# One decoder layer on eight cores: where norms are squared and summed, when strands of work are due, and which engine copies values

## The diff under test

The squares of the mixer's norm for B0 and B1 go into the large work buffer R, after block A1 has finished with it, and no longer into hM and yM. Two norms, F1A0 (the first of the program) and ZB1 (the last), have their sum matmuls issued as each square comes, and no longer after the last one. The very first gate and up products are issued together, tile by tile, by the new function `both`. The feed-forward strand yields at the modelled landing time of its next slab. The copies of the attention's values from PSUM go from VectorE to ScalarE. The strand of the sample's attention moves ahead of those of B0 and B1 in the list.

```diff
@@ -362,6 +363,10 @@
     def finish(self): pass
 
 
+ONE_BY_ONE = ("F1A0", "ZB1")
+FIRST = (("f1", "A"), 0, 0, "A0")
+
+
 class TensorProgram(Program):
     def slab(self, w):
         i, n, dst = w
@@ -383,8 +388,24 @@
             ins = self.e.matmul(out, l, r, start=(i == 0), stop=(i == len(pairs) - 1))
         return ins
 
+    def both(self, F, t, fl, b, w, slot, uslot, nid):
+        C, e, W, f0 = self.C, self.e, BLK[b][1], FCOL[b]
+        self.slab(w)
+        pg, pu = self.room(slot), self.room(uslot)
+        m = w[2][:, :].rearrange("p (s k c) -> p s k c", s=2, k=8)
+        for k in range(8):
+            if k % 2 == 0:
+                e.wait_ge(*self.ev("h", nid, k // 2))
+            one = e.matmul(pg[:, 0:W], m[:, 0, k, :], C.hF[:, k, f0:f0 + W], start=(k == 0), stop=(k == 7))
+            if k == 7:
+                one.then_inc(*self.filled(slot, "gfull", F, t, fl, b))
+            two = e.matmul(pu[:, 0:W], m[:, 1, k, :], C.hF[:, k, f0:f0 + W], start=(k == 0), stop=(k == 7))
+        two.then_inc(*self.filled(uslot, "gu", F, t, fl, b))
+
     def gate(self, F, t, fl, b, w, slot, ti, nid, first):
         C, e, W, f0 = self.C, self.e, BLK[b][1], FCOL[b]
+        if (F, t, fl, b) == FIRST:
+            return
         if first:
             self.slab(w)
         ps = self.room(slot)
@@ -414,10 +437,16 @@
             ps = self.room(slot)
             self.group(ps[:, 0:W], [(C.onesm[:], pair_of(sq, W, i)) for i in range(4)]).then_inc(*self.filled(slot, "sum", nid))
             return
+        ps = self.room(slot)
+        sb = sq[:, 0:4 * W].bitcast(BF16).rearrange("p (c t) -> p c t", c=8)
+        if nid in ONE_BY_ONE:
+            for c in range(8):
+                e.wait_ge(*self.ev("sq", nid, c))
+                ins = e.matmul(ps[:, 0:W], C.onesm[:], sb[:, c, :], start=(c == 0), stop=(c == 7))
+            ins.then_inc(*self.filled(slot, "sum", nid))
+            return
         e.wait_ge(*self.ev("sq", nid, 6))
         e.wait_ge(*self.ev("sq", nid, 7))
-        ps = self.room(slot)
-        sb = sq[:, 0:4 * W].bitcast(BF16).rearrange("p (c t) -> p c t", c=8)
         self.group(ps[:, 0:W], [(C.onesm[:], sb[:, c, :]) for c in range(8)]).then_inc(*self.filled(slot, "sum", nid))
 
     def mem_sum(self, slot):
@@ -824,6 +853,14 @@
                                bias=C.nmx[k][:, i:i + 1], accum_out=C.den[k][:, i:i + 1])
             if i % 2 == 1:
                 ins.then_inc(*self.taken(slots[i // 2], "ex", ai, i // 2))
+
+    def values(self, ai, p, b, h, slots, yfr):
+        C, e = self.C, self.e
+        for f in yfr:
+            e.wait_ge(*self.ev(*f))
+        for dc in range(2):
+            e.wait_ge(*self.full(slots[dc]))
+            e.copy(C.yM8[:, 2 * h + dc, :], C.psb[slots[dc][0]][:, :]).then_inc(*self.taken(slots[dc], "o", b, h, dc))
 
     def turn(self, ai, k, p, slot, free):
         C, e = self.C, self.e
@@ -1130,14 +1167,6 @@
             ins = e.tensor_scalar(C.Pn[k][:, i * 256:(i + 1) * 256], C.P[k][:, i * 256:(i + 1) * 256], C.rec[k][:, i:i + 1], None, ALU.mult)
         ins.then_inc(*self.up("pn", "pn", ai))
 
-    def values(self, ai, p, b, h, slots, yfr):
-        C, e = self.C, self.e
-        for f in yfr:
-            e.wait_ge(*self.ev(*f))
-        for dc in range(2):
-            e.wait_ge(*self.full(slots[dc]))
-            e.tensor_copy(C.yM8[:, 2 * h + dc, :], C.psb[slots[dc][0]][:, :]).then_inc(*self.taken(slots[dc], "o", b, h, dc))
-
     def out_s(self, ai, slots):
         C, e = self.C, self.e
         for i in range(2):
@@ -1294,15 +1323,21 @@
                 ready = max(ready, K.when(("h", nid_of(fid, b), 3)) - 1.0)
             free = K.when(ti[1]) if ti[1] else 0.0
             tt_user[t_] = ("a", F, t, fl, b)
+            together = (F, t, fl, b) == FIRST
+            if together:
+                u = K.take()
+                E.both(F, t, fl, b, w, g, u, nid_of(fid, b))
+                K.pe(8 * W, max(ready, 0.0))
             E.gate(F, t, fl, b, w, g, ti, nid_of(fid, b), first)
             end = K.pe(8 * W, max(ready, 0.0))
             end = K.dve(0.154 + W / 960.0, K.act(0.17 + W * 0.00083, max(end, free), "tanh"))
             K.give(g, end)
             if b != "S":
                 yield 0.0
-            u = K.take()
+            if not together:
+                u = K.take()
             E.up_proj(F, t, fl, b, w, u, g, ti)
-            end = K.dve(0.154 + W / 960.0, max(K.pe(8 * W), end))
+            end = K.dve(0.154 + W / 960.0, max(K.P if together else K.pe(8 * W), end))
             K.t["a", F, t, fl, b] = K.give(u, end)
 
         def down(t, nf, d, b, w, first):
@@ -1319,6 +1354,7 @@
             ws = []
             for fl in range(head):
                 ws.append(slab(C.W[fid + "gu"][f0 + fl]))
+                yield land(ws[fl])
                 for b in front:
                     for s in hidden(t, fl, b, ws[fl], b == blocks[0]):
                         yield s
@@ -1330,6 +1366,8 @@
                     yield s
             for fl in range(nf):
                 w = ws[fl] if fl < head else slab(C.W[fid + "gu"][f0 + fl])
+                if F != ("f1", "A") or t < 2:
+                    yield land(w)
                 for b in back if fl < head else blocks:
                     for s in hidden(t, fl, b, w, b == blocks[0]):
                         yield s
@@ -1344,6 +1382,7 @@
             if t < 2:
                 for dp in range(4):
                     w = slab(C.W[fid + "d"][4 * t + dp], 2 * nf * 128)
+                    yield max(land(w), K.when(("a", F, t, nf - 1, blocks[0])))
                     for b in blocks:
                         for half in range(2):
                             down(t, nf, 2 * dp + half, b, w, b == blocks[0] and half == 0)
@@ -1354,6 +1393,8 @@
             else:
                 ws = [slab(C.W[fid + "d"][4 * t + dp], 2 * nf * 128) for dp in range(4)]
                 order = ["S", "B0", "B1"] if F == ("f2", "B") else blocks
+                if F != ("f1", "A"):
+                    yield max(land(ws[0]), K.when(("a", F, t, nf - 1, order[0])))
                 for b in order:
                     for d in range(8):
                         down(t, nf, d, b, ws[d // 2], b == order[0] and d % 2 == 0)
@@ -1478,15 +1519,17 @@
     def stats_m(b):
 
         nid = "M" + b
-        buf, other = ("hM", "B0") if b[1] == "0" else ("yM", "B1")
-        if b[0] == "A":
-            for s in until(("hF", "f1", other)):
+        buf = {"A0": "hM", "A1": "yM"}.get(b)
+        if buf is not None:
+            for s in until(("hF", "f1", "B" + b[1])):
                 yield s
+            sq, fr = (C.hM if buf == "hM" else C.yM), list(at[buf])
         else:
-            for s in until(("hF", "f2", "A" + b[1]), ("sum", "F2A1")):
+            for s in until(("Rfree", "A1")):
                 yield s
-        sq = C.hM if buf == "hM" else C.yM
-        for s in tiles(nid, b, sq, ("f1", b[0]), list(at[buf])):
+            off = 2048 * int(b[1])
+            sq, fr = C.R[:, off:off + 2048], list(at["R"])
+        for s in tiles(nid, b, sq, ("f1", b[0]), fr):
             yield s
         yield squared(nid)
         summed(nid, b, sq, buf)
@@ -1494,7 +1537,7 @@
 
     def mixer(b):
         nid = "M" + b
-        for s in until(("sum", nid), ("sum", "M" + b[0] + "1"), *([("q", b[0] + "0")] if b[1] == "1" else [])):
+        for s in until(("sum", nid), ("sum", "M" + b[0] + "1"), *([("q", b[0] + "0")] if b[1] == "1" else []), *([("sum", "F2A1")] if b == "B0" else [])):
             yield s
         products(nid, 1, b, lambda c: C.hM8[:, c, :], list(at["hM"]))
         for s in until(*({"A1": [("Rfree", "S"), ("Rfree", "A0"), ("yfree", "A0")], "B1": [("Rfree", "B0"), ("yfree", "B0")]}.get(b, []))):
@@ -1502,7 +1545,7 @@
         ws, cb, ti, sl = {}, {}, {}, {}
         ws[4] = slab(C.W["win"][4])
         yield max(begun(nid), land(ws[4]))
-        rfr, yfr = list(at["R"]) + ([("sy",)] if b == "A1" else []), list(at["yM"])
+        rfr, yfr = list(at["R"]) + {"A1": [("sy",)], "B0": [("sum", "MB1")]}.get(b, []), list(at["yM"])
 
         def proj(cc):
             j = cc // 2
@@ -1692,8 +1735,8 @@
                     vs[h] = (K.take(), K.take())
                     E.values(ais[h], turned(b, k), b, h, vs[h], yfr if h == 0 else [])
                     end = K.pe(2048, K.when(("pt", h)))
-                    K.give(vs[h][0], K.dve(0.69, end))
-                    K.t["o", h] = K.give(vs[h][1], K.dve(0.69))
+                    K.give(vs[h][0], K.act(0.61, end))
+                    K.t["o", h] = K.give(vs[h][1], K.act(0.61))
             if t >= 8 and before is not None:
                 next(before, None)
             yield due
@@ -1953,7 +1996,7 @@
 
     opening()
     ffns = main()
-    live = [[0.0, i, g] for i, g in enumerate((early(), blocks_a(), mixer_s(), blocks_a1(), stats_b(), blocks_b0(), blocks_b1(), sample(), ffns))]
```

(2 more changed lines are left out.)

## The computation

```python
def layer_forward(x, ...):                                  # x: 2176 positions x 1024
    x = x + 0.5 * swiglu(rmsnorm(x, ffn1_norm), ...)         # 1024 -> 2 x 2816 -> 1024
    h = rmsnorm(x, mix_norm)
    u_lru, gate, u_pool = split(h @ w_in, 3)                 # 1024 -> 512 + 512 + 512
    y_lru = gelu(gate) * rglru(causal_conv(u_lru))           # scan along positions
    y_pool = pool_scale * block_diag(trailing_means(u_pool) - u_pool)
    x = x + concat(y_lru, y_pool) @ w_out
    x = x + cross_attend(rmsnorm(x, xattn_norm), mem_k, mem_v, wq, wo)   # 4 heads, 256 memory tokens
    x = x + 0.5 * swiglu(rmsnorm(x, ffn2_norm), ...)
    return x
# rmsnorm(x, g) = x * rsqrt(mean(x * x) + 1e-6) * g; a last rmsnorm follows the layer
```

## Baseline

| | before |
|---|---|
| median time of the kernel | 1436.04 us |
| the profiled execution | 1437.07 us |
| its span on the slowest core (core 6) | 1435.5 us |
| spans of the eight cores | 1428.5 to 1435.5 us |
| TensorE (PE) busy | 1366.7 us, 95% |
| VectorE (DVE) busy | 844.7 us, 59% |
| ScalarE (ACT) busy | 507.5 us, 35% |
| GpSimd (POOL) busy | 143.5 us, 10% |
| chain that ended last | 88% PE, 4% DVE, 4% DMA, 2% issue, 2% ACT |

### Profiler output for the unedited kernel

One profiled execution on the slowest core, in us unless ns is written; L12 is line 12 of the kernel. 1 busy time (PEld: TensorE's weight loads), 2 busy tenths in 40 slices (PEclk: granted clock), 3 DMA queues, 4 the chain that ended last, 5 costly groups with the idle time before them and its releaser, 6 DMA issues.

```text
span 1435.5 us, 23245 instructions; the slowest of 8 cores (1428.5 to 1435.5 us)
## 1 busy us (share of the span) xinstructions
PE 1366.7 (95%) x7553; PEld 681.7 (47%) x7696; DVE 844.7 (59%) x1580; ACT 507.5 (35%) x957; POOL 143.5 (10%) x303
## 2 busy tenths in 40 slices
PE   4999999999999998999989999999999999999996
PEld 1456555544445454445434445444454455555552
DVE  3654444478765756754667764666646754444445
ACT  2321321135723334534453724236335342010123
POOL 1001000000011011011001110110111011000000
PEclk9999999999999999999999999999999999999998
DMA  9689633336486589776456776596867588334303
GB/s 229 108 187 182 117 67 68 69 57 108 84 145 102 84 130 162 131 133 105 85 98 115 123 131 103 103 148 109 139 114 127 90 199 151 67 60 74 67 2 132
DMA packets 44613, 161.57 MB, mean 113 GB/s; under 512 B 5328, under 2 KB 7376, under 8 KB 43216
## 3 DMA queue, kind: packets, MB, share of 16 engines
q0 software_dynamic: 38448, 137.77, 58.0%
q1 hardware_dynamic: 6048, 22.30, 4.6%
HBM read 286.14 MB, written 11.67 MB: 207 GB/s over the span
## 4 chain that ended last, share of the span: by engine, by line
PE 88%; DVE 4%; DMA 4%; issue 2%; ACT 2%; DVEq 0%; SPq 0%; ACTq 0%; POOL 0%; POOLq 0%
PE psb L383 81%; PE psb L517 4%; DMA ring<-f1d 2%; DVE hF L920 2%; PE psb L593 1%; PE psb L557 1%; DMA xT<-x 1%; DVE xT L920 1%; PE psb L571 1%; DMA ring<-f2gu 0%; DVE nmx L1119 0%; ACT R L823 0%; ACT RS L823 0%; ACT sgt L637 0%; DVE R L994 0%
## 5 line engine op out<-in xcount | busy, mean ns | idle before, releaser
L383 PE MATMUL psb<-hF,ring 128*128 128x512 bf16 (+1 forms) x3447 | 663.1, 348 | 17.4 <-DVE hF L920 9.1
L383 PEld LDWEIGHTS psb<-hF,ring 128*128 128x128 bf16 x3520 | 312.6, 98 | 348.8 <-issue 31.7
L383 PE MATMUL psb<-a,ring 128*128 128x512 bf16 (+1 forms) x1722 | 333.0, 348 | 14.1 <-DMA ring<-f1d 6.4
L637 ACT ACTIVATE sgt<-psb 128x512 f32<-128x512 f32 (+1 forms) x220 | 117.0, 533 | 441.3 <-PE psb L383 413.1
L383 PEld LDWEIGHTS psb<-a,ring 128*128 128x128 bf16 x1760 | 157.0, 98 | 176.3 <-issue 19.3
L874 DVE SCALAR_TENSOR_TENSOR sgt<-sgt,psb 128x512 f32<-128x512 f32 (+1 forms) x220 | 133.1, 605 | 165.9 <-ACT sgt L637 164.8
L890 DVE SCALAR_TENSOR_TENSOR xT<-psb,xT 128x512 f32<-128x512 f32 (+1 forms) x240 | 137.5, 605 | 85.6 <-PE psb L383 82.9
L882 DVE TENSOR_TENSOR a<-sgt,psb 128x512 bf16<-128x512 f32 (+1 forms) x220 | 133.4, 606 | 52.2 <-PE psb L383 33.6
L383 PE MATMUL psb<-hM,ring 128*128 128x512 bf16 x625 | 146.4, 379 | 1.3 <-DMA ring<-win 0.5
L383 PEld LDWEIGHTS psb<-hM,ring 128*128 128x128 bf16 x640 | 62.6, 98 | 73.6 <-issue 1.8
L655 ACT ACTIVATE hM<-xT 128x512 f32<-128x512 f32 x80 | 48.8, 632 | 91.2 <-DVE xT L1111 53.8
(11 more groups left out here) (176 smaller groups left out, 1043.8 us busy)
## 6 DMA issues: line engine op xcount, KB each, us to landing
ring<-f1gu POOLq DMA_DIRECT2D x44, 512.0 KB, 8.2
ring<-f2gu POOLq DMA_DIRECT2D x44, 512.0 KB, 6.2
ring<-win POOLq DMA_DIRECT2D x30, 512.0 KB, 7.2
ring<-wout POOLq DMA_DIRECT2D x20, 512.0 KB, 6.4
ring<-wq POOLq DMA_DIRECT2D x20, 512.0 KB, 7.6
ring<-wo POOLq DMA_DIRECT2D x20, 512.0 KB, 6.8
ring<-ck POOLq DMA_DIRECT2D x16, 512.0 KB, 6.7
ring<-cv POOLq DMA_DIRECT2D x16, 512.0 KB, 5.9
```

Of the source, the lines that this page charges most:

```text
L383: ins = self.e.matmul(out, l, r, start=(i == 0), stop=(i == len(pairs) - 1))
L637: e.activation(C.sgt[t_][:, 0:W], C.psb[slot[0]][:, 0:W], AF.Tanh, scale=0.5).then_inc(*self.up("tanh", "t", F, t, fl, b))
```

## Forecast, written ahead of the run

TensorE was taken to bound the kernel, so only its idle time and slow clock could be won. Opening 4, end 1.6 and middle 5 sum to about 10.5 us, giving 1425.5 us, range 1416 to 1435 us.

## Measured

Change in run time: -0.57%.

The kernel takes 1428.96 us against 1436.04 us, 7.1 us less; the ratio is 0.9943, with a 95% interval of 0.9925 to 0.9960. The median of 1428.96 us still holds two of five runs in which a whole die had a granted clock of 0.82 to 0.85 and the time was over 1660 us; such runs are left out of every ratio and of every time of a run from here on, and without them the changed kernel takes 1428.05 us, 8.0 us less than before.

The account below looks back on a forecast made before the run.

Parts of the forecast that it names:

- the opening: Program start: first sum ends some 2.5 us earlier, up products fill gaps between arriving tiles (up to 3 us); 4 us counted.
- the tail: Kernel end: seven of the eight sum matmuls leave it, 7/8 of 1.89 us, about 1.6 us; last products follow directly.
- the middle: Between the ends: idle time and part of a lowered clock can be won; 5 us counted out of about 20.
- no longer wait for hM and yM: Middle, norms of B0 and B1: freed from this wait, among the changes behind the 5 us; no size of its own.
- The rival named: Sample's loads and mixers' slabs share a stretch; slab waits grow from 7 to over 20 us, about 1444 us; slower: 0.09.

## Review

### Why the prediction was right, and where its middle failed

The forecast was 1425.5 us, in a range of 1416 to 1435 us that holds the measured time, with 4 us from the opening, 1.6 us from the tail and 5 us from the middle. Measured were 4.3, 1.7 and 1.6 us, as means over the cores. The main cause of the measured gain is the work at the two ends, 6.0 of these 7.6 us: with the early sums and the joined gate and up products alone the kernel took 1431.75 us, 4.3 us below the 1436.0 us of the kernel before beside it. The rest of the change has parts worth more than that, and they nearly cancel: the middle won 13.6 us and lost 12.0 us again. That the total fell so near to the forecast is therefore in part luck.

**The opening was right in size, for one reason too few.** The forecast let the first sum end 2.5 us earlier and the up products fill the gaps between arriving tiles. The sum ends at 18.1 instead of 20.5 us, and the second slab's products start at 28.77 us after a 2.2 us wait for that slab: the weight slabs took part back, as the forecast allowed. Its amount has two sources: 2.7 us come from the first sum and the joined products, for which the forecast counted 4 us, and the other 1.6 us from the due times of the feed-forward strand, which the forecast did not count there; without them the opening was 323.6 us and with them 321.9 us.

**The tail was right.** Seven of eight sum matmuls were to leave it, for 1.6 us; it became 1.7 us shorter, and one matmul of 0.38 us stands behind the last square.

**The middle failed at one step: that the norms of B0 and B1 "no longer wait for hM and yM" was counted as a gain. It was a loss of 12.9 us, 12.0 us of it in the middle.** With only these squares put back in hM and yM the kernel took 1415.11 us against 1428.05 us. The old wait for the buffers had also kept the squares behind the second network's products on ScalarE and VectorE. In R they may start as soon as A1's attention is done with it, and then they stand in front. This is the changed kernel at the two places where the second network begins, for A0 and A1 at about 710 us and for B0 and B1 at about 1143 us, in the timelines of its engines (start us, length us, engine, operation, idle before):

```profile
690.62 1.02 PE L388 MATMUL psb<-hM,onesm 128*128 128x512 bf16 x4 [0.99 <-DVE hM L937]
...
693.86 0.63 ACT L694 ACTIVATE rstd<-rstd 128x512 f32<-128x512 f32 x1
...
706.88 2.69 ACT L684 ACTIVATE R<-xT 128x512 f32<-128x512 f32 x5
...
709.83 1.03 PE L388 MATMUL psb<-hM,onesm 128*128 128x512 bf16 x4
...
710.68 0.69 DVE L937 TENSOR_TENSOR R<-R 128x512 bf16<-128x512 f32 x1 [0.82 <-ACT R L684]
...
712.71 0.69 DVE L937 TENSOR_TENSOR R<-R 128x512 bf16<-128x512 f32 x1 [1.34 <-ACT R L684]
...
713.32 1.88 DVE L927 SCALAR_TENSOR_TENSOR xT<-psb,xT 128x512 f32<-128x512 f32 x3
715.12 10.68 DVE L957 SCALAR_TENSOR_TENSOR hF<-xT,gains_s,rstd 128x512 bf16<-128x512 f32 x16
...
716.67 1.01 PE L388 MATMUL psb<-hF,ring 128*128 128x512 bf16 x2 [5.81 <-DVE hF L957]
...
1140.51 1.03 PE L388 MATMUL psb<-hM,onesm 128*128 128x512 bf16 x4
1143.01 0.59 PE L388 MATMUL psb<-hF,ring 128*128 128x512 bf16 x2 [1.47 <-DVE hF L957]
1144.33 1.01 PE L388 MATMUL psb<-hF,ring 128*128 128x512 bf16 x2 [0.73 <-DVE hF L957]
1145.66 1.01 PE L388 MATMUL psb<-hF,ring 128*128 128x512 bf16 x2 [0.31 <-DVE hF L957]
1146.98 6.05 PE L388 MATMUL psb<-hF,ring 128*128 128x512 bf16 x18 [0.31 <-DVE hF L957]
1152.87 1.89 PE L388 MATMUL psb<-hM,onesm 128*128 128x512 bf16 x8
```

The norm of A0 had its sum at 690.62 us and its reciprocal root at 693.86 us, so its products (hF) did not wait for these. What kept them back at this place is their turn: VectorE did its instructions in the order in which they stand, first the pair sums in R, which wait for squares of ScalarE with gaps of up to 1.34 us, then three residual adds, and only at 715.12 us the products. PE waits 5.81 us for the first. The Trainium skill says the same of VectorE and ScalarE in "TensorE: Matmul & The Clock Gate", section "Architectural detail: the array is 16× 32×32, not 1× 128×128": their queues are strictly first in, first out. By that rule an early instruction that isn't urgent delays a late one that is, and the trace agrees with its 5.81 us.

With the squares back in hM and yM, the same stretches read (timelines of VectorE and PE, the slowest core):

```profile
709.09 10.68 DVE L957 SCALAR_TENSOR_TENSOR hF<-xT,gains_s,rstd 128x512 bf16<-128x512 f32 x16
...
722.40 0.69 DVE L937 TENSOR_TENSOR hM<-hM 128x512 bf16<-128x512 f32 x1
...
708.15 1.03 PE L388 MATMUL psb<-hM,onesm 128*128 128x512 bf16 x4
709.01 1.67 PE L388 MATMUL psb<-a,ring 128*128 128x512 bf16 x7
710.65 0.59 PE L388 MATMUL psb<-hF,ring 128*128 128x512 bf16 x2
...
1126.06 9.23 PE L388 MATMUL psb<-a,ring 128*128 128x512 bf16 x42
1135.12 7.07 PE L388 MATMUL psb<-hF,ring 128*128 128x512 bf16 x32
```

The products begin at 709.09 us, 0.9 us after the sum of A1's norm has started, and the pair sums of the mixer's norm (hM here) come behind them, at 722.40 us. The middle is 12.0 us shorter. The wait at 711 to 717 us accounts for 5.8 us of it. The second place accounts, by an estimate from these rows, for about 6.1 us: 1.47 us of waiting, and 24 matmuls that took 9.9 us (1143.01 to 1152.87) at the pace at which VectorE delivers its products, where with the products at hand they take 5.3 us (32 in 7.07 us), 4.6 us less. That the loss is caused by the place of the squares, and not by the buffer, is shown twice: with the squares left in R and only held back until the products were issued, the kernel took 1417.88 us, without the 5.81 us wait. How the earlier squares bring about the second wait, some 400 us later, is not shown. In both runs with the squares behind the products the feed-forward strand has 42 matmuls of down products left there to fill the time, and in the changed kernel none; but with the value copies back on VectorE the squares are early as well, and there are 76 such matmuls and no wait. So early squares do not always bring it; the order of the other strands decides too.

**What the middle won was larger than counted.** The forecast counted 5 us. With the squares put back in hM and yM the rest of the change made the middle 13.6 us shorter than before (1051.2 against 1064.8 us); the squares in R cost 12.0 us of that, and 1.6 us are left. How the 13.6 us are shared among the due times, the sample's place and the copies is not shown, since each part was taken out of the whole change and they depend on each other. Taking out the due times alone cost 8.6 us (1436.62 us), 6.8 us of it in the middle; the waits for slabs at 500 to 600 us, 7.4 us before and 3.8 us after, were then back at 7.2 us. They were back at 7.4 us with only the value copies on VectorE again, so the due times need the rest of the order to shorten them. Putting the sample's strand back alone cost 19.5 us (1447.59 us): its output projection and norm then ran alone from about 1184 to 1206 us, with 13.7 us of waits. In the kernel before, the strand stood in that same place and cost only two waits of 0.8 and 1.0 us, so the 19.5 us are not a gain over that kernel.

**The rival named did not come.** The sample's loads nearer to the full stretch were feared to lengthen the waits for slabs to over 20 us. On core 1 the DMA share at 740 to 900 us rose from 0.69 to 0.97, and PE waited for no slab there; at 500 to 600 us these waits fell to 3.8 us.

### What to carry to other kernels

A wait for a buffer can be what keeps work of low urgency behind urgent work on an engine that runs in order; before freeing it, look at what stands behind that work in the queue, and if the buffer is freed all the same, keep the order with an explicit hold. When a change has several parts that reorder work, take out one at a time: a net gain of 8.0 us here hid a loss of 12.9 us. Parts that change a shared order do not add up, so what a part is worth depends on what else is in. Work at the two ends of a kernel, where little else can fill the time, gave most of the gain that could be read from the rows beforehand.

### What the hardware showed that was not expected

After the wait of 5.81 us that ended at 716.67 us, TensorE's matmuls came 0.43 us apart until about 724.4 us, the lower level of its clock (1.2 GHz), and then about 0.21 us apart; the granted clock of 700 to 740 us is 0.87. Each matmul has a weight load (PEld), and these rows show the step; the last row is the stretch of 700 to 740 us in the run with the squares back in hM and yM:

```profile
724.01 0.15 PEld L388 LDWEIGHTS psb<-hF,ring 128*128 128x128 bf16 x1 [0.28 <-issue]
724.43 1.18 PEld L388 LDWEIGHTS psb<-hF,ring 128*128 128x128 bf16 x6 [0.27 <-issue]
...
700.00:740.00 40.00, 36.33 (x169) 15.59 (x167) 26.71 (x41) 20.23 (x32) 4.23 (x8) 1.00 0.67 110
```

In that run five waits of 0.73 us each, within ten microseconds at the same place, left the granted clock of that stretch at 1.00. The Trainium skill gives 426.7 and 215.7 ns from start to start for 512 columns at the two levels ("TensorE: Matmul & The Clock Gate", section "Wait — 56ns, not 53.3ns?"); the trace agrees, with 0.43 us (21.67 to 22.10 us) and 0.22 us (25.97 to 26.19 us). The lower clock cost no time there, since VectorE set the pace: its sixteen products took 10.68 us in both kernels, and the first 24 matmuls on them took 9.7 us in both, from 716.67 to 726.37 us with most of them at the lower clock, and from 710.65 to about 720.35 us with the clock at its full level.
